# Small rows of an expert turned at the head of the loop of small blocks, from a single row buffer

### Which function is being tuned?

```python
def expert_block(args):
    xb, e = args
    return (jax.nn.silu(xb @ w_g[e]) * (xb @ w_u[e])) @ w_d[e]
```

### What does the change do?

The turn of small rows goes out of `big` and stands at the head of each pass of `tail`; an expert without a small block turns none. Behind it, ahead of the small gate and up, stands the down product that ended the pass before the change. The two row buffers xg_first and xg_more become one, xgt, with one semaphore, tail_rows_in. GpSimd gathers the next small block's rows once the pass has turned the last ones, and the first rows of the next expert as the first thing in `close`, behind a wait for the gather before it. `down` now waits for its rows in two halves, as the down product of slot 1 in `close` did already, so aT_lo of a small block is written in two instructions that count one each, and the counts are renumbered (`halves`, `turned`). ScalarE and VectorE follow TensorE's order: copy of the turned rows, copies of y, then the small silu and product.

```diff
@@ gpsimd: big
-            pool.wait_ge(first_in, 16 * (e + 1))
-            if not is_zero(e):
-                pool.wait_ge(more_in, 16 * (e + t))
-                pool.wait_ge(xT_ps, turned(e, t) - 4)
+            pool.wait_ge(tail_rows_in, 16 * (e + t + 1))
...
-            gather_tail(xg_more, more, more_in)
             if ahead > 2:
                 load_lists(e + 3)
-            if ahead:
-                pool.wait_ge(xT_ps, turned(e, t) + 1)
-                hold(pool, held)
-                gather_tail(xg_first, first_rows, first_in)
@@ gpsimd: tail
+            pool.wait_ge(xT_ps, turned(e, t) + 1)
+            hold(pool, held)
+            gather_tail(more)
             scatter(2 * e + t, 0)
...
-            pool.wait_ge(xT_ps, turned(e, t) + 2)
             pool.wait_ge(tail_in, 16 * (t + 1))
             hold(pool, held)
-            gather_tail(xg_more, more, more_in)
@@ gpsimd: close
+            if ahead:
+                pool.wait_ge(tail_rows_in, 16 * (e + t + 1))
+                hold(pool, held)
+                gather_tail(first_rows)
@@ tensor
-        def down(d, s):
+        def down(d, s, ready):
             pe.wait_ge(y_act, d + 1)
-            down_part(psG, 0, s, range(KE)).then_inc(y_ps, 1)
+            pe.wait_ge(aT_lo_s, ready + 1)
+            down_part(psG, 0, s, (0, 1))
+            pe.wait_ge(aT_lo_s, ready + 2)
+            down_part(psG, 0, s, (2, 3)).then_inc(y_ps, 1)
             pe.wait_ge(y_dve, d + 1)
             down_part(psH, 1, s, range(KE)).then_inc(y_ps, 1)
@@ tensor: big
             rows_times((psA, psB), gate_ps, "gate")
-            turn_tail(xg_first, first_in, e + 1)
             pe.wait_ge(lo_s["up"], CHUNKS * (e + 1))
@@ tensor: tail
+            pe.wait_ge(xT_lo, turned(e, t))
+            turn_tail(e + t + 1)
+            pe.wait_ge(lo_s["down"], CHUNKS * (e + 1))
+            down(2 * e + t, 0, halves(e, t))
             pe.wait_ge(xT_lo, turned(e, t) + 1)
             pe.wait_ge(silu_s, parts(e + 1, t))
             tail_times(psA, gate_ps, "gate")
             pe.wait_ge(prod_s, parts(e + 1, t))
             tail_times(psB, up_ps, "up")
-            turn_tail(xg_more, more_in, e + t + 1)
-            pe.wait_ge(lo_s["down"], CHUNKS * (e + 1))
-            pe.wait_ge(aT_lo_s, parts(e + 1, t))
-            down(2 * e + t, 0)
@@ scalar and vector: big
-            turn_tail(turned(e, t) + 1)
@@ vector: tail
+            turn_tail(turned(e, t) + 1)
+            dve.wait_ge(added, emptied(2 * e + t))
+            copy_y(2 * e + t, 0, listed(e, t) + 2)
             dve.wait_ge(up_ps, parts(e + 1, t) + 1)
...
-            turn_tail(turned(e, t) + 2)
-            dve.wait_ge(added, emptied(2 * e + t))
-            copy_y(2 * e + t, 0, listed(e, t) + 2)
             dve.wait_ge(aT_hi_s, parts(e + 1, t) + 1)
             hold(dve, held)
-            v.tensor_tensor(aT_lo[:, :, 0:TAIL], act_of_tail[:].rearrange("p (k c) -> p k c", k=KE),
-                            aT_hi[:, :, 0:TAIL].bitcast(F32), ALU.subtract).then_inc(aT_lo_s, 1)
+            for pair in (slice(0, 2), slice(2, 4)):
+                v.tensor_tensor(aT_lo[:, pair, 0:TAIL], act_of_tail[:].rearrange("p (k c) -> p k c", k=KE)[:, pair],
+                                aT_hi[:, pair, 0:TAIL].bitcast(F32), ALU.subtract).then_inc(aT_lo_s, 1)
```

More of the change, by code:

```diff
@@ L1659, in experts @@
     y = [sb(f"y_{s}", [P, D]) for s in range(2)]
-    xg_first, xg_more = sb("xg_first", [P, D]), sb("xg_more", [P, D])
+    xgt = sb("xgt", [P, D])
     gT_hi, gT_lo = sb("gT_hi", [P, KD, BIG], F16), sb("gT_lo", [P, KD, BIG], F16)
@@ L1739, in parts, with halves @@
         return 2 * e + t
+    def halves(e, t):
+        return 2 * e + 2 * t
     def turned(e, t):
-        return 5 * e + 4 + t
+        return 4 * e + 4 + t
     def listed(e, t):
@@ L1800, in tail_of, with gather_tail @@
             return tail_lists[:, bass.ds(e, 1), i].rearrange("p o w -> p (o w)")
-        def gather_tail(rows, listing, signal):
-            pool.indirect_dma_start(rows[0:TAIL, :], None, hn_dram, bass.IndirectOffsetOnAxis(ap=listing[0:TAIL, 0:1], axis=0),
-                                    bounds_check=SEQ + P - 1).then_inc(signal, 16)
+        def gather_tail(listing):
+            pool.indirect_dma_start(xgt[0:TAIL, :], None, hn_dram, bass.IndirectOffsetOnAxis(ap=listing[0:TAIL, 0:1], axis=0),
+                                    bounds_check=SEQ + P - 1).then_inc(tail_rows_in, 16)
         def scatter(d, s):
@@ L1867, in close @@
             if ahead > 1:
-                pool.wait_ge(xT_ps, turned(e, t) + 5)
+                pool.wait_ge(xT_ps, turned(e, t) + 4)
                 gather(e + 2, 1)
@@ L1923, in turn_half, with turn_tail @@
             m.then_inc(xT_ps, 1)
-        def turn_tail(rows, landed, number):
-            pe.wait_ge(landed, 16 * number)
+        def turn_tail(number):
+            pe.wait_ge(tail_rows_in, 16 * number)
             hold(pe, held)
             for c in range(KD):
-                m = nc.tensor.transpose(psE[:, c * TAIL:(c + 1) * TAIL], rows[0:TAIL, c * P:(c + 1) * P], ident[0:TAIL, 0:TAIL])
+                m = nc.tensor.transpose(psE[:, c * TAIL:(c + 1) * TAIL], xgt[0:TAIL, c * P:(c + 1) * P], ident[0:TAIL, 0:TAIL])
             m.then_inc(xT_ps, 1)
@@ L1985, in close @@
             pe.wait_ge(lo_s["down"], CHUNKS * (e + 1))
[L1986 to L1994, removed]
+            down(2 * e + t, 1, halves(e, t0))
+            down(2 * e + t + 1, 0, halves(e, t))
         def expert(e):
@@ L2071, in big @@
                 act.wait_ge(y_ps, 2 * parts(e, t))
-                act.wait_ge(aT_lo_s, parts(e, t))
+                act.wait_ge(aT_lo_s, halves(e, t))
             for c in range(CHUNKS):
@@ L2085, in tail @@
         def tail(e, p, t, i):
-            act.wait_ge(gate_ps, parts(e + 1, t) + 1)
-            act.wait_ge(aT_lo_s, parts(e + 1, t))
-            s_.activation(act_of_tail[:], psA[:, 0:KE * TAIL], ACT.Silu, scale=inverse(p, "gate")).then_inc(silu_s, 1)
-            turn_tail(turned(e, t) + 2)
+            turn_tail(turned(e, t) + 1)
             act.wait_ge(added, emptied(2 * e + t))
             copy_y(2 * e + t, 0, listed(e, t) + 2)
+            act.wait_ge(gate_ps, parts(e + 1, t) + 1)
+            act.wait_ge(aT_lo_s, halves(e + 1, t))
+            s_.activation(act_of_tail[:], psA[:, 0:KE * TAIL], ACT.Silu, scale=inverse(p, "gate")).then_inc(silu_s, 1)
             act.wait_ge(prod_s, parts(e + 1, t) + 1)
@@ L2100, in close @@
                 upper("gate", 1 - p, 0)
-                turn_rows(0, turned(e, t) + 1)
+                turn_rows(0, turned(e, t))
             if not is_zero(e):
@@ L2106, in close @@
                 upper("gate", 1 - p, 1)
-                turn_rows(1, turned(e, t) + 1)
+                turn_rows(1, turned(e, t))
             act.wait_ge(added, emptied(2 * e + t))
```

10 lines of the change are left out of this document (4 added, 6 removed).

### What did one profiled run look like?

The page is one execution under the profiler, slowest core; times in us unless marked ns, Lnnn a source line. Parts: engine busy times, 40 slices in busy tenths (PEclk is TensorE's granted clock), DMA queues, the critical chain, the costliest instruction groups (busy, mean ns, idle before and its releaser), DMA issues.

```text
span 2653.0 us, 59693 instructions
## 1 busy us (share of the span) xinstructions
PE 2538.9 (96%) x19448; PEld 1780.9 (67%) x19449; DVE 1762.8 (66%) x3615; ACT 1604.6 (60%) x2613; POOL 870.2 (33%) x948
## 2 busy tenths in 40 slices
PE   5899999999999999999399999999999999999996
PEld 2345555555555555555178888888888888888885
DVE  5677777777777777777645656665665565556643
ACT  7565566555655566555455667766776665567742
POOL 1132222322332222322333433344333343343432
PEclk9899999999999999999799999999999999999998
DMA  9476666666666666666677778877886768588852
GB/s 312 92 167 154 156 153 166 157 160 151 162 165 154 156 154 166 159 157 145 188 225 229 215 238 265 251 203 236 264 254 203 243 195 243 165 244 268 250 134 49
DMA packets 550283, 507.24 MB, mean 191 GB/s; under 512 B 412779, under 2 KB 412940, under 8 KB 549212
## 3 DMA queue, kind: packets, MB, share of 16 engines
q1 hardware_dynamic: 517372, 405.56, 53.4%
q0 software_dynamic: 32720, 100.60, 15.7%
q10 hardware_dynamic: 144, 0.52, 0.0%
HBM read 322.09 MB, written 87.36 MB: 154 GB/s over the span
## 4 chain that ended last, share of the span: by engine, by line
PE 88%; DMA 4%; DVE 3%; ACT 2%; issue 2%; SPq 1%; POOL 1%; DVEq 0%; POOLq 0%; ACTq 0%
PE psG L612 11%; PE psG L1937 8%; PE psH L1937 8%; PE psA L1899 8%; PE psB L1899 8%; PE psC L1899 6%; PE psD L1899 6%; PE psE L612 6%; PE psF L612 6%; PE psD L612 6%; PE psC L612 6%; PE psH L612 3%; PE psE L1930 1%; DMA wo_all<-in_w_out 1%; DMA wi_all<-in_w_in 1%
## 5 line engine op out<-in xcount | busy, mean ns | idle before, releaser
L612 PE MATMUL psG<-wi_all,both_xT 128*128 128x512 f16 x1536 | 346.0, 381 | 2.9 <-DVE qsq L1404 2.9
L612 PEld LDWEIGHTS psG<-wi_all,both_xT 128*128 128x128 f16 x1536 | 148.7, 98 | 179.7 <-issue 8.3
L1813 POOL COPY scatter_rows<-pending 128x1 int32<-128x1 int32 x79 | 68.8, 870 | 484.5 <-DVE y L2177 317.9
L2030 ACT ACTIVATE unread<-wi_all 128x4096 fp8e4<-128x4096 f32 x62 | 223.5, 3605 | 6.4 <-issue 6.4
L873 ACT ACTIVATE prob<-prob,soft,s_stat 128x256 f32<-128x256 f32 x256 | 150.6, 589 | 99.7 <-DVE soft L1297 99.7
L612 PE MATMUL psE<-wo_all,both_mT 128*128 128x512 f16 x768 | 179.9, 385 | 3.2 <-DMA both_mT<-prob 2.7
L612 PE MATMUL psF<-wo_all,both_mT 128*128 128x512 f16 x768 | 176.2, 379 | 0.0
L2163 DVE SCALAR_TENSOR_TENSOR gate_lo<-wi_all,own,gate_hi 128x2048 f16<-128x2048 f32 x64 | 150.2, 2348 | 38.5 <-ACT gate_hi L2034 38.5
L2163 DVE SCALAR_TENSOR_TENSOR up_lo<-wi_all,own,up_hi 128x2048 f16<-128x2048 f32 x64 | 147.8, 2350 | 35.4 <-issue 32.0
L612 PE MATMUL psC<-wi_all,both_xT 128*128 128x512 f16 x768 | 171.0, 379 | 0.0
L612 PE MATMUL psD<-wi_all,both_xT 128*128 128x512 f16 x768 | 171.0, 379 | 0.0
(11 more groups left out here) (404 smaller groups left out, 7469.1 us busy)
## 6 DMA issues: line engine op xcount, KB each, us to landing
wi_all<-in_w_gate SPq DMA_DIRECT2D x32, 2048.0 KB, 13.0
wi_all<-in_w_up SPq DMA_DIRECT2D x32, 2048.0 KB, 10.6
wi_all<-in_w_down SPq DMA_DIRECT2D x32, 2048.0 KB, 16.6
um<-u_rows SPq DMA_DIRECT2D x64, 256.0 KB, 2.8
out_rows<-h SPq DMA_DIRECT2D x32, 512.0 KB, 3.0
xt<-in_x SPq DMA_DIRECT2D x31, 512.0 KB, 3.8
xres<-in_x SPq DMA_DIRECT2D x31, 512.0 KB, 4.6
hn_rows<-xres SPq DMA_DIRECT2D x31, 512.0 KB, 2.9
```

The source lines that it names most:

```text
L612: m = nc.tensor.matmul(ps, left[:, l, k, :], weights.half(r, k, n, width), start=(k == opens and j == 0), stop=(k == closes and j == 2))
L1813: g.tensor_copy(scatter_rows[s][:], pending[:, s, 0:1]).then_inc(named, 1)
L2030: s_.activation(unread[:].bitcast(mybir.dt.float8e4), w, ACT.Abs, accum_out=sums(p, n), saturate=False).then_inc(summed, 1)
```

### What were the times without the change?

| | |
|---|---|
| median of 3 runs | 2656.02 us (2655.84 to 2657.56) |
| profiled execution | 2654.61 us, span of its instructions 2653.0 us |
| TensorE busy | 2538.9 us, 96% of the span; mean granted clock 0.981 of full |
| VectorE, ScalarE, GpSimd busy | 66%, 60%, 33% |
| chain that ended last | TensorE 88%, DMA 4%, VectorE 3%, ScalarE 2% |

### Faster or slower?

Change in run time: -0.63%.

The changed kernel takes 2641.38 us (median of 6 runs, 2638.39 to 2644.91) against 2656.58 us (6 runs, 2654.38 to 2660.85) for the kernel before: a ratio of 0.9937, 95% interval 0.9927 to 0.9947, or 15.2 us less. The forecast was 2643.1 us, 2634 to 2651. The profiled execution has a span of 2638.6 us, 14.4 us under that of before.

A forecast was written before the change was run, and what follows sets the result against it. TensorE, busy 1164.66 of 1168 us where the experts run, was taken as the bound. Turns taken out (-22.6 us) and gaps put in (+9.8) gave -12.9 us: 2656.02 to 2643.1 us, range 2634 to 2651.

The forecast's parts named there:

- The turn taken out: Between gate and up, each turn costs TensorE 0.73 us; 31 go with gain, the first expert's without: 22.6 us out.
- The stop in psG: In a small block's moved down product, the seventh matmul waits for aT_lo; 0.63 to 0.74 us, 15 times.
- T: Start of the last psD matmul, from which the forecast counts its times; 1725.52 us in the cycle shown.
- The sum put into a small block: The gap in the moved down product, taken as 0.65 us, bounds 0 and 1.0; 15 times, 9.8 us put in.
- the wait for the small product: In the closing part behind small up, transposes into psA wait for it; between 0 and 0.38 us, counted as 0.
- The one row buffer: GpSimd's gather for the next turn lands in time with a single buffer; margin of 11 us behind a small block.
- No gap: In psG, aT_lo's chain is met and TensorE does not stop; 2633.4 us, chance 0.13.
- The clock lost at the stop in psG: Half speed behind each of 15 stops inside psG, 1.7 us each, 25.5 us; 2668.6 us, chance 0.05.
- Late rows: At the turn, the one buffer's rows come late, 15 us per microsecond; 2673 us with 2 us, chance 0.03.
- Another wait: On TensorE, the time taken out comes back as waits for weights or scatters; 2650 to 2658 us, chance 0.09.

The follow-up runs named there:

- experiment 2: Changed kernel with eight transposes of a constant into psE, unread, put back between gate and up of each expert; 2660.78 us, ratio 1.0017 to the kernel before.
- experiment 1: Changed kernel with a small block's down product ordered psG k=0,1, psH k=0,1, then psG and psH k=2,3; 2633.19 us, ratio 0.9908 to the kernel before.
- second pair: Kernel before and changed kernel each run once more, unchanged, for a second trace; 2655.74 and 2639.04 us.
- experiment 5: Changed kernel with the gather of the next expert's first small rows moved to the end of the closing part, behind its scatters; 2681.52 us.
- experiment 4: Changed kernel with the turn back between gate and up, only for experts with a small block; pass is gate, up, down without a turn; 2626.77 us.
- experiment 6: Kernel of experiment 4 with psG's first half (k=0,1) between the half turns of the closing part, in every expert but the last; 2621.37 us.
- experiment 3: Changed kernel with a small block's down product back at the end of the pass, the turn left at its head; 2685.73 us.

### Why the prediction came out right

- **The turn taken out, 31 x 0.73.** Right: 0.73 to 0.76 in the beat without a small block, and 0.734 by experiment 2. The first expert gained nothing from it, as forecast: it took 0.8 us more in the first pair of traces and 0.0 in the second, with a wait for the diagonal of 4.48 and 5.11 us, which was 2.31 and 2.72.
- **The stop in psG.** Right in place, cause (experiment 1) and count, and nearly in size: the seventh matmul at T + 2.76 to 2.88 (once 3.14) against T + 2.85 to 2.96, since TensorE followed VectorE by 0.06 and not 0.15 us. The pieces of psG together, from start to start, take 0.53 to 0.67 us more than before, against 0.63 to 0.74.
- **The sum put into a small block: 0.65, mis-sized.** Over the 28 experts it is (28 x 0.73 - 9.98) / 12 = 0.87 us, or 0.78 by the second pair, whose trace of before has hiccups of its own. The missing part stands in two pieces counted at nothing: half turns behind the small up (0.13 us, of which about 0.07 is the wait for the small product, within its bounds of 0 to 0.38) and the hiccup in small up (about 0.15; a matmul that waits for nothing shown). 15 x 0.87 = 13.1 and not 9.8, so these terms give -22.6 + 13.1 = -9.5 us.
- **What made up for it, unforeseen.** The second expert's stop and its half speed (about 4.0 us beside the two terms above) and 2.0 us at the end. -9.5 - 4.0 - 2.0 = -15.5, against 15.2 measured. The start of the experts and the half speed in the last one are left out, since they stand in one pair of traces alone. The forecast of 2643.1 was 1.7 us off, but two errors of 3.3 and 6.0 us, of opposite sign, lie under that: the mechanism was right, and that the number is so near is partly luck.
- **The one row buffer.** Right, and only because of where the gather stands. Behind a small block it goes out at 1739.23, T + 18 where T + 23.6 was read, and a gather's 9.6 us are in long before T + 46; with the same buffer and a late gather (experiment 5) 40 us are lost. So the Trainium skill's advice to double-buffer ("Trainium Kernel Development and Optimization", Best Practices) holds here in its aim, the transfer under the compute; the trace does not agree that it takes a second buffer.
- **The rivals.** No gap: false. The clock lost at the stop in psG: false, its mean is 1.00 with stops of up to 0.39 us of idle time in that stretch. Late rows: false here, true in experiment 5. Another wait: only the small pieces above.

Not settled: why the second small up stops in the kernel before. The stop stands in both traces of it and in experiments 4 (which takes 49.34 us for that expert) and 6 (49.66), where the small gate and up come right behind the big up, and in neither trace of after nor in experiments 1 and 2 (45.97 and 47.24), where a down product comes between. Experiments 3 and 5 don't have it either; there TensorE has waited 2.59 us for tT_lo or 3.21 us for the gather just before. The trace shows what stands beside it. Among its DMA packets are those of a queue that it calls instruction, the same line on the pages of both kernels (packets, MB, share):
```profile
q8 instruction: 22, 0.36, 0.1%
```
In the kernel before one of these 16 KB packets runs from 1413.05 to 1414.13, and the stop from 1413.38 to 1415.59. From 1340 us on the ten traces have 16 stops of over 1 us with nothing named; each begins 0.3 to 1.2 us after the start of such a packet and ends 1.2 to 1.7 us after its end, though most packets stand beside no stop. From 1430 to 2560 us, where TensorE's loop over the experts repeats, no trace has such a packet, and none has such a stop. In the changed kernel the packet nearest to its second small up is in at 1419.68, and that small up starts at 1420.19. So these stops go with program text that TensorE runs for the first time (its first and last expert are written out, the second is the first pass of its loop). That is an association in time; no run tried it by moving the code alone.

The 2.0 us at the end are GpSimd's last drain: 7.54 us in both traces of the kernel before and 5.54 to 5.58 in all eight traces of kernels with one row buffer. These have 32 gathers fewer, among other things; what shortens the drain was not tried.

### What carries over to other kernels?

Where one engine is busy in nearly every microsecond, read its timeline from start to start and take out what is done for every case but used in some; but price what the new order puts next to each other, since a product that is moved up meets an operand whose chain has not ended. Such a stop can often be filled with ready matmuls (experiments 1 and 6) or avoided by asking first (experiment 4). One buffer is enough when its refill is issued as soon as it has been read, and its distance to the next use is longer than queue and landing together.

### What did the runs show of the hardware that was not expected?

- The length of a stop does not tell whether the clock is lost behind it. In experiment 3, stops of 2.59 us are followed by a mean clock of 1.00 in one cycle and 0.97 in another, and stops of 2.71 us by 1.00 and 0.93. In the last expert the stop of 1.90 us in the kernel before was followed by slow matmuls (12 in 4.60 us), and those of 1.82 us in its other execution (12 in 3.01) and of 2.06 us in experiment 4 were not; the second expert of experiment 4 lost the clock behind 1.73 us.
- Where TensorE's program is run for the first time it can stop for 1.2 to 2.2 us with nothing named, in both executions of the kernel before, each time beside a packet of the queue called instruction.
- One matmul in a row of 96 small ones, 0.03 us apart, came 0.14 to 0.21 us late (0.17 to 0.24 from start to start), with nothing waited for, in every small block of the 28 experts in five traces, all of the order with the down product ahead of the small gate.
- GpSimd's drain behind the last scatter took 7.54 us in one kernel and 5.54 in the other, in two executions each.
